# Decay rows loaded by DMA, and level products on the even block columns alone, in a recurrent stage

**Profile.** The page is one execution under the profiler, slowest core; times in us unless marked ns, Lnnn a source line. Parts: engine busy times, 40 slices in busy tenths (PEclk is TensorE's granted clock), DMA queues, the critical chain, the costliest instruction groups (busy, mean ns, idle before and its releaser), DMA issues. The chain is left out here.

```text
span 3417.2 us, 51854 instructions
## 1 busy us (share of the span) xinstructions
PE 3177.6 (93%) x19337; PEld 2949.3 (86%) x19337; DVE 1889.6 (55%) x2852; ACT 1062.3 (31%) x1961; POOL 942.6 (28%) x673
## 2 busy tenths in 40 slices
PE   5999988999799999999999988989799999999996
PEld 2999978999568999999998776767689999999994
DVE  3999966566233645555456754434336545545555
ACT  1222223444213522222222643333326222222224
POOL 0322215555032422222222212010124322222222
PEclk8999999999779999999999999999999999999998
DMA  4444641110211111111111020000211111111111
GB/s 202 168 167 162 214 146 38 33 38 19 99 57 37 34 47 43 43 46 46 43 43 43 26 72 25 32 26 26 77 37 35 46 48 44 43 43 49 43 37 52
DMA packets 83909, 216.12 MB, mean 63 GB/s; under 512 B 9224, under 2 KB 40712, under 8 KB 82640
## 3 DMA queue, kind: packets, MB, share of 16 engines
q1 hardware_dynamic: 32928, 122.84, 10.4%
q10 hardware_dynamic: 50864, 91.67, 8.1%
HBM read 185.78 MB, written 28.71 MB: 63 GB/s over the span
## 5 line engine op out<-in xcount | busy, mean ns | idle before, releaser
L338 PE MATMUL PS<-HH,WH 128*128 128x354 f32 (+1 forms) x3528 | 1161.4, 329 | 80.3 <-issue 23.2
L342 PE MATMUL PS<-HH,WL 128*128 128x354 f32 (+1 forms) x3528 | 1152.9, 327 | 0.0
L341 PE MATMUL PS<-HL,WH 128*128 128x354 f32 (+1 forms) x3528 | 1152.2, 327 | 0.0
L334 POOL TENSOR_TENSOR WL<-RAW,WH 128x1024 fp32r<-128x1024 f32 x193 | 508.4, 2634 | 1116.1 <-ACT WH L329 1116.1
L338 PEld LDWEIGHTS PS<-HH,WH 128*128 128x128 f32 x3528 | 672.1, 190 | 96.9 <-issue 81.4
L341 PEld LDWEIGHTS PS<-HL,WH 128*128 128x128 f32 x3528 | 672.4, 191 | 2.2
L342 PEld LDWEIGHTS PS<-HH,WL 128*128 128x128 f32 x3528 | 670.6, 190 | 0.0
L1702 DVE SCALAR_TENSOR_TENSOR X<-PS,ADA,X 128x354 f32<-128x354 f32 (+1 forms) x704 | 329.6, 490 | 437.5 <-PE PS L342 436.8
L329 ACT ACTIVATE WH<-RAW 128x1024 fp32r<-128x1024 f32 x199 | 211.0, 1060 | 553.4 <-PE PS L338 553.1
L338 PE MATMUL PS<-FH,WH 128*128 128x354 f32 (+1 forms) x960 | 326.0, 340 | 9.9 <-DVE X L1702 9.8
L1677 DVE SCALAR_TENSOR_TENSOR CF<-UF,PSF,CF 128x1060 f32<-128x1060 f32 x176 | 333.7, 1952 | 0.0
(11 more groups left out here) (289 smaller groups left out, 4063.5 us busy)
## 6 DMA issues: line engine op xcount, KB each, us to landing
RAW<-ws SPq DMA_DIRECT2D x199, 512.0 KB, 3.2
ADR<-wada ACTq DMA_DIRECT2D x72, 512.0 KB, 4.9
scr<-V ACTq DMA_DIRECT2D x32, 530.0 KB, 3.5
AD<-wada SPq DMA_DIRECT2D x4, 2048.0 KB, 23.7
X<-xT SPq DMA_DIRECT2D x1, 4240.0 KB, 17.0
ZL<-scr ACTq DMA_DIRECT2D x8, 530.0 KB, 3.3
scr<-OH ACTq DMA_DIRECT2D x8, 530.0 KB, 2.7
KF<-scr ACTq DMA_DIRECT2D x8, 512.0 KB, 3.9
```

The costliest lines, as they stand in the source:

```text
L334: e.tensor_tensor(WL[u][:, :], RAW[:, u, :], WH[u][:, :].bitcast(fp32), ALU.subtract).then_inc(lo_done, 1)
L338: mm = e.matmul(out, WH[w][:, c:c + 128], mh, start=first, stop=False)
L341: e.matmul(out, WH[w][:, c:c + 128], ml, start=False, stop=False)
L342: return e.matmul(out, WL[w][:, c:c + 128], mh, start=False, stop=last)
```

**Old kernel.**

| what | value |
|---|---|
| median of the runs | 3416.5 us |
| the profiled execution | 3419.38 us, span 3417.2 us |
| TensorE busy (share of the span) | 3177.6 us (93%) |
| VectorE busy | 1889.6 us (55%) |
| ScalarE busy | 1062.3 us (31%) |
| GpSimd busy | 942.6 us (28%) |
| TensorE busy from 680 to 723 us | 41.00 of 43 us, granted clock 1.00 |
| VectorE, ScalarE, GpSimd busy in that stretch | 25.56, 19.28, 22.75 us |

**Task.**

```python
def gdn_chunk_step(S, inp):
    q, k, v, g, beta = inp
    G = jnp.cumsum(g, axis=-1)
    gam = jnp.exp(jnp.where(incl, G[..., :, None] - G[..., None, :], -jnp.inf))
    kk = jnp.einsum('bhik,bhjk->bhij', k, k)
    a_mat = jnp.where(strict, beta[..., :, None] * kk * gam, 0.0)
    eG = jnp.exp(G)[..., None]
    rhs = jnp.concatenate([beta[..., None] * v, beta[..., None] * k * eG], axis=-1)
    sol = lax.linalg.triangular_solve(jnp.eye(C, dtype=jnp.float32) + a_mat, rhs,
                                      left_side=True, lower=True, unit_diagonal=True)
```

**Modification.** For all tiles but the first, the cumulative decay is transposed once, stored to DRAM (36 KB) and read back per tile into all partitions (`GB`, 512 KB); the exponentials read it there, GpSimd adds the causal mask to it, and `gam` is made from that. The matmuls of `pe_gb` and `pe_mask` remain for the first tile alone. In the levels, the products, the copy and the subtraction take only the even block columns, as strided views. The factor `UU` has two buffers in place of three, and `GB` takes the third's place.

```diff
+        def left(t, P, s):
+            return t.rearrange("p (k two s) -> p k two s", two=2, s=s)[:, :, 0, :]
+        def lefts(t, s):
+            return t.rearrange("p h (k two s) -> p h k two s", two=2, s=s)[:, :, :, 0, :]
 def pe_pp(e, i, n):
-                    mm = e.matmul(PS[0:P, g, (h % 4) * 128:(h % 4) * 128 + P], AM[am(i, n + 1) % 3][0:P, h, 0:P], TT[i % 2][0:P, h, 0:P], start=True, stop=True)
+                    mm = e.matmul(left(PS[0:P, g, (h % 4) * 128:(h % 4) * 128 + P], P, s), AM[am(i, n + 1) % 3][0:P, h, 0:P],
+                                  left(TT[i % 2][0:P, h, 0:P], P, s), start=True, stop=True)
 def pe_tn(e, i, n):
-                        mm = e.matmul(out, U[0:P, h, 0:P], PP[0:P, h, 0:P], start=True, stop=True)
+                        mm = e.matmul(left(out, P, s), U[0:P, h, 0:P], left(PP[0:P, h, 0:P], P, s), start=True, stop=True)
-                        mm = e.matmul(out, PP[0:P, h, 0:P], U[0:P, h, 0:P], start=True, stop=True)
+                        mm = e.matmul(out[0:s, s:P], PP[0:P, h, 0:s], U[0:P, h, s:P], start=True, stop=True)
 def pe_ks(e, i):
-            if i < LAST - 1:
-                e.wait_ge(gam_rdy, 8 * (i + 3))
-            else:
-                e.wait_ge(aq_rdy, 2 * (LAST + 1))
+            e.wait_ge(aq_rdy, 2 * min(i + 2, LAST + 1))
 def pe_gdn(e):
+            pe_gt(e)
-                    if n == 0 and a <= LAST:
-                        pe_gb(e, a)
-                    if n == 1 and a <= LAST:
-                        pe_mask(e, a)
 def act_pp(a, i, n, g):
-            a.activation(grp(PP, g, P)[:, :, 0:P], bank(g, P, P), ACT.Copy).then_inc(pp_rdy, 1)
+            a.activation(lefts(grp(PP, g, P)[:, :, 0:P], LEVELS[n]), lefts(bank(g, P, P), LEVELS[n]), ACT.Copy).then_inc(pp_rdy, 1)
 def act_eg(a, i):
             a.wait_ge(ssk_rdy, i + 1)
+            if i:
+                a.wait_ge(gb_ld, 16 * i)
+                a.activation(SQ[0][:, :, 0:P], GB[:, :, 0:P], ACT.Exp).then_inc(eg_rdy, 2)
+                return
 def act_gam(a, i, g):
-            a.wait_ge(mask_ps, 2 * i + g + 1)
+            if i:
+                a.wait_ge(gb_rdy, i + 1)
+                src = GB[0:P, h, 0:P] if i else PS[:, FB_ + g, (h % 4) * 128:(h % 4) * 128 + 128]
 def vec_level(v, i, n):
-                    v.tensor_tensor(grp(W, g, P)[:, :, 0:P], grp(W, g, P)[:, :, 0:P], bank(2 + g, P, P), ALU.subtract).then_inc(t_rdy, 1)
+                    w = lefts(grp(W, g, P)[:, :, 0:P], s)
+                    v.tensor_tensor(w, w, lefts(bank(2 + g, P, P), s), ALU.subtract).then_inc(t_rdy, 1)
+        def pool_gm(p, i):
+            p.wait_ge(eg_rdy, 2 * i + 2)
+            p.tensor_tensor(GB[0:P, :, 0:P], GB[0:P, :, 0:P], con(C_NEG, P, P).unsqueeze(1).to_broadcast([P, 8, P]), ALU.add).then_inc(gb_rdy, 1)
 def pool_gdn(p):
                 if a <= LAST:
-                    pool_gb(p, a)
+                    pool_gm(p, a)
                 pool_mask(p, i, 2)
                 pool_mask(p, i, 3)
 sync
+            sp.wait_ge(gx, 9)
+            sp.dma_start(gsc, GTR[0:8 * (GT + 1), :]).then_inc(gt_st, 16)
+            sp.wait_ge(gt_st, 16)
+            for i in range(1, GT + 1):
+                if i > 1:
+                    sp.wait_ge(gam_rdy, 8 * i)
+                sp.dma_start(GB[:, :, :], gsc[8 * i:8 * i + 8, :].rearrange("h t -> (h t)").partition_broadcast(128)).then_inc(gb_ld, 16)
```

More of the change, by code:

```diff
@@ L191, in build @@
             + [(n, W8, fp32) for n in ("KF0", "KF1", "KF2", "QE0", "QE1", "QE2", "VF", "SQ0", "SQ1", "VB0", "VB1", "VB2", "GAM",
-                                       "M10", "M11", "AM0", "AM1", "AM2", "UU0", "UU1", "UU2", "TT0", "TT1", "SP0", "PP")])
-        KF, QE, VF, SQ, VB, GAM, M1, AM, UU, TT, SP0, PP = (units[0:3], units[3:6], units[6], units[7:9], units[9:12], units[12],
-                                                            units[13:15], units[15:18], units[18:21], units[21:23], units[23], units[24])
+                                       "M10", "M11", "AM0", "AM1", "AM2", "UU0", "UU1", "GB", "TT0", "TT1", "SP0", "PP")])
+        KF, QE, VF, SQ, VB, GAM, M1, AM, UU, GB, TT, SP0, PP = (units[0:3], units[3:6], units[6], units[7:9], units[9:12], units[12],
+                                                            units[13:15], units[15:18], units[18:20], units[20], units[21:23], units[23],
+                                                            units[24])
         KD = phase_memory(RAW_AT, [("KD0", W8, fp32), ("KD1", W8, fp32), ("KD2", W8, fp32)])
@@ L197, in build @@
         SS0 = KF[0]
+        GTR = TT[1][:, 0, :]
         ZL, SQC, OG, RS8, ROWS = phase_memory(FREE, [
@@ L266, in build @@
         scr = nc.dram_tensor("scr", (QKVB + ZB, 128, T), fp32, kind="Internal").ap()
+        gsc = nc.dram_tensor("gsc", ((GT + 1) * HEADS, 128), fp32, kind="Internal").ap()
         x_ld, par_ld, c_ld = sem("x_ld"), sem("par_ld"), sem("c_ld")
@@ L293, in build @@
             "sqc_rdy", "ss_ps", "rs_rdy", "rb_ps", "og_rdy", "oh_rdy", "ol_rdy", "rb_ev"))
-        ln_g, sum_rdy, mean_ps, cen_rdy, lsq_rdy, var_ps, std_rdy, nrl_rdy, x_rdy = (sem(n) for n in (
-            "ln_g", "sum_rdy", "mean_ps", "cen_rdy", "lsq_rdy", "var_ps", "std_rdy", "nrl_rdy", "x_rdy"))
+        sum_rdy, mean_ps, cen_rdy, lsq_rdy, var_ps, std_rdy, nrl_rdy, x_rdy = (sem(n) for n in (
+            "sum_rdy", "mean_ps", "cen_rdy", "lsq_rdy", "var_ps", "std_rdy", "nrl_rdy", "x_rdy"))
         psf_rdy, uf_ev, cf_ch, cf_rdy, sil_rdy, ft_rdy, fh_rdy, fl_rdy, dn_ps, dn_ev, tlf_rdy = (sem(n) for n in (
@@ L308, in build @@
             "v_ld", "t1k_ps", "t1q_ps", "t1v_ps", "sqk_rdy", "sqq_rdy", "ssk_rdy", "ssq_rdy", "rho_rdy", "kd_rdy", "vb_rdy"))
-        gb_rdy, gb_ps, eg_rdy, mask_ps, gam_rdy, kk_ps, m1_rdy, kq_ps, aq_rdy, qe_rdy = (sem(n) for n in (
-            "gb_rdy", "gb_ps", "eg_rdy", "mask_ps", "gam_rdy", "kk_ps", "m1_rdy", "kq_ps", "aq_rdy", "qe_rdy"))
+        gb_rdy, gb_ps, eg_rdy, gb_ld, gt_st, gam_rdy, kk_ps, m1_rdy, kq_ps, aq_rdy, qe_rdy = (sem(n) for n in (
+            "gb_rdy", "gb_ps", "eg_rdy", "gb_ld", "gt_st", "gam_rdy", "kk_ps", "m1_rdy", "kq_ps", "aq_rdy", "qe_rdy"))
         am_rdy, u_rdy, t_rdy, pp_ps, pp_rdy, tn_ps = (sem(n) for n in ("am_rdy", "u_rdy", "t_rdy", "pp_ps", "pp_rdy", "tn_ps"))
@@ L863, in build @@
         FA, FB_ = 4, 6
+        def left(t, P, s):
+            return t.rearrange("p (k two s) -> p k two s", two=2, s=s)[:, :, 0, :]
+        def lefts(t, s):
+            return t.rearrange("p h (k two s) -> p h k two s", two=2, s=s)[:, :, :, 0, :]
         def pe_pp(e, i, n):
-            P = TP[i]
+            P, s = TP[i], LEVELS[n]
             e.wait_ge(am_rdy, am(i, n + 1) + 1)
@@ L872, in pe_pp @@
                 for h in heads(g):
-                    mm = e.matmul(PS[0:P, g, (h % 4) * 128:(h % 4) * 128 + P], AM[am(i, n + 1) % 3][0:P, h, 0:P], TT[i % 2][0:P, h, 0:P], start=True, stop=True)
+                    mm = e.matmul(left(PS[0:P, g, (h % 4) * 128:(h % 4) * 128 + P], P, s), AM[am(i, n + 1) % 3][0:P, h, 0:P],
+                                  left(TT[i % 2][0:P, h, 0:P], P, s), start=True, stop=True)
                 mm.then_inc(pp_ps, 1)
         def pe_tn(e, i, n):
-            P = TP[i]
-            U = UU[i % 3]
+            P, s = TP[i], LEVELS[n]
+            U = UU[i % 2]
             for g in G2:
@@ L883, in pe_tn @@
                     past(e, uf_rdy, 2 * (i - 1) + g + 1)
+                    if i == 0:
+                        e.wait_ge(gx, 9)
                 for h in heads(g):
@@ L916, in pe_t1v, with pe_gb, pe_mask, pe_gt @@
             pe_to_tokens(e, i, VF, FA, t1v_ps)
[L918 to L921, removed]
+        def pe_gb(e):
+            e.wait_ge(gb_rdy, 1)
             for g in G2:
                 for h in heads(g):
-                    mm = e.matmul(PS[:, FB_ + g, (h % 4) * 128:(h % 4) * 128 + P], SQ[1][0:P, h, :], con(C_CUM, P, P), start=True, stop=True)
+                    mm = e.matmul(PS[:, FB_ + g, (h % 4) * 128:(h % 4) * 128 + 128], SQ[1][:, h, :], con(C_CUM), start=True, stop=True)
                 mm.then_inc(gb_ps, 1)
-        def pe_mask(e, i):
-            P = TP[i]
+        def pe_mask(e):
             for g in G2:
-                e.wait_ge(eg_rdy, 2 * i + g + 1)
+                e.wait_ge(eg_rdy, g + 1)
                 for h in heads(g):
[L932 to L935, removed]
+                    out = PS[:, FB_ + g, (h % 4) * 128:(h % 4) * 128 + 128]
+                    e.matmul(out, SQ[1][:, h, :], con(C_CUM), start=True, stop=False)
+                    mm = e.matmul(out, ident, con(C_NEG), start=False, stop=True)
+                mm.then_inc(gb_ps, 1)
+        def pe_gt(e):
+            e.transpose(PS[0:8 * (GT + 1), 3, 0:128], GCN[:, :], ident).then_inc(ab_ps, 1)
         def pe_gram(e, i, b, rhs, done):
@@ L948, in pe_kq @@
         def pe_kq(e, i):
-            if i < 2:
-                e.wait_ge(gam_rdy, 8 * (i + 1))
+            if i == 0:
+                e.wait_ge(gam_rdy, 8)
+            elif i == 1:
```

(55 more changed lines are left out.)

**Forecast.** TensorE was taken to bound the recurrent stage; a tile period of 45.5 us, 2.4 more, gave plus 18 us over 7.5 tiles, and the half clock plus 14: plus 32 us, so 3448 us, range 3420 to 3480 us.

**Outcome.** The kernel now needs 1.7% more time.

The changed kernel took 3473.81 us (median, 3470.32 to 3474.36) against 3416.6 us before: 57 us more, a ratio of 1.0167 with the interval 1.0149 to 1.0184. The profiled execution has a span of 3471.2 us.

The account below looks back on a forecast made before the run.

Parts of the forecast that it names:

- When level 1 starts: In each tile of the recurrent stage, level 1 starts 13.1 us after the first product instead of 6.2: 6.9 us lost.
- What the removed matmuls save: On TensorE in seven full tiles, cumulative rows (16 instructions, 1.79 us) and masked rows (32, 3.57 us) go away.
- How long a tile was before: In the recurrent stage, a full tile takes 43 us, with TensorE busy for 41; the period sum used 43.1 us.
- What the strides give: In the levels, the weight load limits half-width products, so strides save only in the last level: 0.9 us per tile.
- the clock's term: On TensorE behind the pause, half speed costs 2.8 us per tile, 21 in all; at two chances in three, plus 14.
- The other side: In the levels, 10 groups halve with the moving columns, 8 us per tile, clock stays up: about 3375 us; faster 14%.

**Why the prediction was right, and where it was off.**

The forecast was a slower kernel, 3448 us within 3420 to 3480; 3473.8 us came out. The direction and the mechanism were right; the size was 32 us where 57 us were measured.

**The main cause.** The masking pass of GpSimd on the next tile's decay rows stands ahead of the mask product that level 1 of this tile needs, and itself waits for exponentials that wait for level 0. TensorE then idles 8.4 us in each steady tile, and the clock halves behind the pause. With that pass moved behind two mask products, and nothing else changed, the kernel took 3385.4 us in place of 3473.8, on a chip where the kernel before took 3418.2.

**When level 1 starts.** The prediction had 13.1 us after level 0, where it was 6.2; the trace after shows 12.9. It was summed from durations of rows: exponentials at 8.3 us (measured 8.1), then two GpSimd passes of 2.36 us (2.34 and about 2.35).

**What the removed matmuls save.** 48 instructions per tile at 112 ns: the instruction count fell from 377 to 329 per tile, and these 5.4 us are won. What pause and savings leave is read from a run in which 32 more products of constants per tile filled the pause (3451.9 us): its tile at the full clock, 1.00, takes 46.18 us with level 1 at its late place, against 44.60 before. So 1.6 us are lost net, where the prediction had 2.4.

**How long a tile was before.** The prediction read 43 us off the timeline and used 43.1, and the stretch from 680 to 723 us was called one full tile. Cut at the same instruction (687.30 and 731.90) a tile is 44.60 us. The error shifted both periods alike, and so hardly the difference: the reading was wrong, and that it cost nothing is luck.

**What the strides give.** The prediction took the load of the 128 weight columns as the limit of a product, and credited the strides only in the last level, where the weights halve too. That held: 16 products of 64 moving columns take 1.73 us behind weights of 128 columns (108 ns each) and 1.08 us behind weights of 64 columns (67 ns each). Moving columns are 64 in both, and products whose 64 columns lie side by side take as long as the strided ones, so the difference is the weights'. The Trainium skill, in "TensorE: Matmul & The Clock Gate", section "LDWEIGHTS (loading the stationary operand)", gives a weight load about P / 1.2 ns for P columns, whatever the rows: an estimate of 107 ns for 128 columns, close to the measured pace of 108, and 53 ns for 64, where the pace is 67. Rows of the loads themselves show 192 ns each for 128 columns at the full clock, but they overlap, one starting every 112 ns in a row of 16. The 134 ns that the prediction took from six products of 32 columns, among wide ones in another stage, were no pace for a long row of products; 108 ns is. So the limit was chosen rightly, but on rows that did not show it. In the last level 0.7 us were saved, not 0.9.

**The step that failed: the clock's term.** The prediction gave the half clock 2.8 us per tile, at two chances in three, 14 us in all. Measured, with that full-clock tile of 46.18 us as the base, the steady tiles of the changed kernel (49.1 to 53.5 us, 51.6 on average) lost 2.9 to 7.3 us to it, 5.4 on average: 38 us over seven tiles, against 11 us (7 times 1.6) for the waits. Together 49 us, and the trace shows 49.5 between the transposes of `V` of tile 1 (553.55 before, 562.85 after) and tile 8 (862.35 and 921.14). The first tile adds 8.0 us and the stage starts 1.3 us later; 2.2 us are won behind the last transposes. That is the 56.6 us.

**Why the term was too small.** The 2.8 us were taken from the first tile before, where whole-width products and transposes brought the clock back within 5.6 us. With the strides undone and the decay rows as changed that held: behind a pause of 8.9 us 2.8 us were lost. In all seven tiles this would have been 20 us, so 6 of the missing 24 us are the two chances in three. The other 18 us are there with half-width products: in two of five steady tiles half speed lasted 15.4 us (7.3 us lost in each), and in two more the clock fell a second time, behind the pause of 1.48 us ahead of the transposes of `V` (1.5 us lost in each). The kernel with the strides undone took 3468.2 us, 5.6 us less than the changed one (the intervals of their ratios to the kernel before overlap), although its tiles have some 2 us more of products and waits (51.09 us less 2.8, against 46.18). The strides alone, on the kernel before, gave 3420.0 against 3418.2 us: they saved their part of TensorE's time and lost it to dips of 1.4 us behind a pause of 1.5 us that had cost no clock before. That the clock stands lower with the strides is thus shown by both runs, which have them alone and leave them out; why it does was not isolated by a run, nor why tiles of the same work fall into three kinds (0.81, 0.83, 0.90).

**The other side.** The way to a faster kernel was that half-width products would run at half the time. They do not: 1.73 against 1.78 us for 16.

**What to carry to other kernels.**

Before work is moved from a busy engine to an idle one, look at its place in that engine's fixed order: what does it wait for, and what stands behind it that the bottleneck needs? Here an engine that had been busy for 23 of 45 us held up the bottleneck by 8 us a tile, and two lines exchanged turned a loss of 57 us into a gain of 33. Price a new pause of TensorE twice, once for itself and once for the clock behind it, and take the second from rows with the same products as will stand there. And a product of float32 behind weights of 128 columns was hardly made faster by halving its moving columns from 128 (1.79 to 1.73 us for 16); with the weights halved too, 16 took 1.08 us.

**What the runs showed of the hardware that was not expected.**

Work that nobody reads made the kernel faster: 32 products of constants per tile in the pause took 22 us off the changed kernel, by holding the clock in four of the eight tile windows at 0.96 or 1.00 and shortening the half speed in others.

In the kernel with the strides alone, a pause of TensorE of 1.48 us was followed by about 3 us at the half clock, where the products ahead of it were half-width (0.96 over each steady tile), while in the kernel before a pause of 1.69 us behind whole-width products left the clock at 1.00. In the changed kernel the same 1.48 us were followed by such a dip in two of the five steady tiles, and in three not.
